# Up half of a feed-forward block: two features at a time as seven products, four of them split into seven again

## What was changed

The blocks are now taken two at a time: block n and block n + 11, n from 1 to 10. Their four groups of 128 columns form one weight matrix, the column halves being the two blocks. The seven outer products are each twice as wide (gate and up of 128 columns). Products 1, 4 and 5 are done whole, as 2 x 4 matmuls over 512 tokens. Products 2, 3, 6 and 7 are each done by seven smaller products in turn, each of them two matmuls over 256 tokens. VectorE makes the inner sums of tokens once, those of weights for each pair, and combines the inner results; ScalarE copies the whole products 1 and 4, the corner of each split one, and does the SiLUs. PSUM is in two sets of four banks, used in turn by successive products. The space of `h` holds the inner operands meanwhile, so the gated rows are stored to a DRAM tensor and loaded again before the down part, tile by tile of 128 tokens (`hv`). VectorE's code for the pairs is written out ten times where it was a loop.

The diff, cut: the lines taken out (the loop over single blocks on each engine) are those of the kernel above and are left out.

```diff
+    hv, tmp, ht = A.at(24576, NT, FF_T, P), A.at(47104, 4, 512), A.at(16384, KD, T)
     s1, s2, s4 = A.at(2048, 4, 512), A.at(0, 4, 512), A.at(4096, 4, 512)
     a11, a12, a21, a22 = xt[:, 0:4, 0:512], xt[:, 4:8, 0:512], xt[:, 0:4, 512:T], xt[:, 4:8, 512:T]
     s3 = a21
...
+    raw = {(i, j): A.at(8192 + 1024 * (2 * i + j), 4, 2 * P) for i in range(2) for j in range(2)}
+    t1, t2, t3, t4 = A.at(6144, 4, 2 * P), A.at(7168, 4, 2 * P), raw[0, 1], A.at(46080, 4, 2 * P)
+    LEFTS = (a11, a12, s2, s1, s3, s4, a22)
+    RIGHTS = (raw[0, 0], raw[1, 0], t2, t1, t3, raw[1, 1], t4)
+    SPLIT = (2, 3, 6, 7)
+    inner = [[A.at(o + 512 * q, 2, 256) for q in range(3)] for o in (24576, 26112, 35840, 37376)]
+    ring = [[A.at(12288 + 1024 * r + 256 * q, 2, P) for q in range(4)] for r in range(2)]
+    e1, e5, part, u = (A.at(38912 + 1024 * q, 4, 256) for q in range(4))
+    za, zb = A.at(43008, 6, 256), A.at(44544, 6, 256)
+    corners = [A.at(48512 + 256 * q, 256) for q in range(2)]
+    results_in = (za, e5, za, zb)
+    all_ps = g.ps.rearrange("p a n -> p (a n)")
+    h_dram = nc.dram_tensor("hidden_dram", (FF_T, P, T), F32).ap().rearrange("r p t -> p r t")
...
+    N = FF_T // 2 - 1
+    SLOT = {2: 0, 6: 1, 4: 2, 5: 3, 7: 4, 1: 5, 3: 6}
+    Q11, Q22, Q12, Q21 = range(1, 5)
...
+        def set_of(n, q):
+            return (7 * (n - 1) + q - 1) % 2
+        def vector_of(n, q):
+            return all_ps[:, 2048 * set_of(n, q):2048 * set_of(n, q) + 7 * 256].rearrange("p (a t) -> p a t", t=256)
+        def flat_of(n, q):
+            return all_ps[:, 2048 * set_of(n, q):2048 * set_of(n, q) + 1024].rearrange("p (a t) -> p a t", t=256)
...
+            def load(n, i, j):
+                f = n + j * K
+                sp.dma_start(raw[i, j][:, :, 0:P], wg(f)[:, 4 * i:4 * i + 4, :]).then_inc(landed[i, j], 16)
+                sp.dma_start(raw[i, j][:, :, P:2 * P], wu(f)[:, 4 * i:4 * i + 4, :]).then_inc(landed[i, j], 16)
+            def store(n, q, i, j):
+                sp.wait_ge(hid, 4 * (n - 1) + q)
+                sp.dma_start(h_dram[:, n + j * K, i * 512:(i + 1) * 512], results_in[q - 1][:, 0:2, :].rearrange("p a t -> p (a t)")).then_inc(kept[q - 1], 16)
+            def bring_low(t):
+                for j in range(2):
+                    sp.dma_start(hv[:, t, j * K:j * K + K - 1, :], h_dram[:, j * K:j * K + K - 1, t * P:(t + 1) * P]).then_inc(back[t], 16)
...
+            for i, j in ((0, 0), (1, 0), (0, 1), (1, 1)):
+                load(1, i, j)
             load_low(1, 1, 1, b11)
...
+            for j in range(4):
+                sp.wait_ge(hidden, j + 1)
+                sp.dma_start(h_dram[:, K * (j // 2), (j % 2) * 512:(j % 2 + 1) * 512], tmp[:, j, :]).then_inc(first_out, 16)
+            for n in range(1, N):
+                sp.wait_ge(pm, groups_done(n, 1))
+                sp.wait_ge(outer_made, 4 * (n - 1) + 1)
+                load(n + 1, 0, 0)
+                store(n, Q11, 0, 0)
+                sp.wait_ge(outer_made, 4 * (n - 1) + 4)
+                load(n + 1, 1, 0)
+                sp.wait_ge(pm, groups_done(n, 5))
+                load(n + 1, 0, 1)
+                store(n, Q22, 1, 1)
+                sp.wait_ge(pm, groups_done(n, 6))
+                load(n + 1, 1, 1)
+                store(n, Q12, 0, 1)
+                store(n, Q21, 1, 0)
             sp.wait_ge(g.x_away, 16 * NT)
...
+            sp.wait_ge(first_out, 64)
+            sp.wait_ge(st_a, 16 * (2 * N - 1))
+            sp.wait_ge(st_e, 16 * N)
+            sp.wait_ge(st_b, 16 * N)
+            bring_low(2)
+            bring_low(3)
+            sp.wait_ge(pm, groups_done(N, 3))
+            bring_low(0)
+            bring_low(1)
             for t in (0, 1):
                 fetch_x(t, x_low)
...
+            sp.wait_ge(pm, groups_done(N, 4))
             for t in (2, 3):
                 fetch_x(t, x_low)
...
+            sp.wait_ge(pm, groups_done(N, 5))
+            load_low(1, 1, 2, b11)
+            store(N, Q22, 1, 1)
+            sp.wait_ge(pm, groups_done(N, 6))
+            load_low(1, 1, 0, b11)
+            sp.wait_ge(pm, groups_done(N, 7))
             sp.dma_start(high, quarter(2, 1)).then_inc(b21, 16)
             for t in range(4, NT):
                 fetch_x(t, x_high)
+            store(N, Q21, 1, 0)
+            sp.wait_ge(st_e, 16 * (N + 1))
+            sp.wait_ge(st_b, 16 * (N + 1))
+            for t in range(4, NT):
+                sp.dma_start(hv[:, t, :, :], h_dram[:, :, t * P:(t + 1) * P]).then_inc(back[t], 16)
             load_piece(1, 2, 0)
             for q in (1, 2):
                 sp.wait_ge(piece_used, q)
...
+            for t in range(4):
+                sp.dma_start(hv[:, t, 0:K, :], quarter(2, 1)[:, :, t * P:(t + 1) * P]).then_inc(b21_again, 16)
...
+            def whole_product(b, q):
+                for a in range(2):
+                    for k in range(4):
+                        last = nc.tensor.matmul(g.ps[:, 4 * ((b + q - 1) % 2) + a, :], RIGHTS[q - 1][:, k, a * P:(a + 1) * P], LEFTS[q - 1][:, k, :], start=(k == 0), stop=(k == 3))
                 last.then_inc(pm, 1)
 
...
+            def split_product(it, b, q):
+                at = SPLIT.index(q)
+                to = all_ps[:, 2048 * ((b + q - 1) % 2):2048 * ((b + q - 1) % 2) + 7 * 256].rearrange("p (a t) -> p a t", t=256)
+                x, y, (i1, i2, i4), (w1, w2, w3, w4) = LEFTS[q - 1], RIGHTS[q - 1], inner[at], ring[at % 2]
+                top, low_k = slice(0, 2), slice(2, 4)
+                def product(p, left, right):
+                    for k in range(2):
+                        last = nc.tensor.matmul(to[:, SLOT[p], :], right[:, k, :], left[:, k, :], start=(k == 0), stop=(k == 1))
+                    return last
+                product(1, x[:, top, 0:256], y[:, top, 0:P])
+                product(2, x[:, low_k, 0:256], y[:, low_k, 0:P])
+                product(3, i4, y[:, low_k, P:2 * P])
+                pe.wait_ge(inner_made, it * 8 + (4 * (b - 1) - 3 + at))
+                product(6, i2, w2)
+                product(5, i1, w1)
+                product(7, x[:, top, 256:512], w3)
+                product(4, x[:, low_k, 256:512], w4).then_inc(pm, 1)
+            credit(pe, pm, 2)
+            with pe.Fori(1, N // 2 + 1) as it:
                 for b in range(2):
...
+                    c = b - 1
+                    pe.wait_ge(rb0, it * 64 + 32 * c)
+                    pe.wait_ge(hidden, 2)
+                    pe.wait_ge(combed, it * 8 + (4 * c - 1))
+                    whole_product(b, 1)
+                    pe.wait_ge(rb2, it * 64 + 32 * c)
+                    pe.wait_ge(hidden, 4)
+                    pe.wait_ge(x_summed, 1)
+                    pe.wait_ge(combed, it * 8 + 4 * c)
+                    split_product(it, b, 2)
+                    pe.wait_ge(x_summed, 2)
+                    pe.wait_ge(outer_made, it * 8 + (4 * c - 2))
+                    pe.wait_ge(whole, it * 4 + (2 * c + 1))
+                    split_product(it, b, 3)
+                    pe.wait_ge(outer_made, it * 8 + (4 * c - 3))
+                    pe.wait_ge(combed, it * 8 + (4 * c + 1))
+                    whole_product(b, 4)
+                    pe.wait_ge(x_summed, 4)
+                    pe.wait_ge(outer_made, it * 8 + (4 * c - 1))
+                    pe.wait_ge(combed, it * 8 + (4 * c + 2))
+                    whole_product(b, 5)
+                    pe.wait_ge(rb3, it * 64 + 32 * c)
+                    pe.wait_ge(x_summed, 3)
+                    pe.wait_ge(whole, it * 4 + (2 * c + 2))
+                    split_product(it, b, 6)
+                    pe.wait_ge(x_summed, 5)
+                    pe.wait_ge(outer_made, it * 8 + 4 * c)
+                    pe.wait_ge(joined, it * 14 + (7 * c + 4))
+                    split_product(it, b, 7)
...
+                    pe.wait_ge(combed, combos_made(N, 6))
...
+            act.wait_ge(first_out, 64)
+            def take_whole(n, q, to):
+                act.wait_ge(pm, groups_done(n, q))
+                nc.scalar.activation(to, flat_of(n, q), ACT.Copy).then_inc(whole, 1)
+            def take_corner(n, q):
+                act.wait_ge(combed, combos_made(n, q) - 2)
+                act.wait_ge(pm, groups_done(n, q))
+                nc.scalar.activation(corners[SPLIT.index(q) % 2], vector_of(n, q)[:, SLOT[1], :], ACT.Copy).then_inc(corner, 1)
+            def gates(n, q, what):
+                act.wait_ge(joined, sums_made(n, what))
+                both = results_in[q - 1][:, 0:2, :]
+                nc.scalar.activation(both, both, ACT.Silu).then_inc(gated, 1)
+            for n in range(1, N + 1):
+                act.wait_ge(joined, sums_made(n - 1, "u2"))
+                take_whole(n, 1, e1)
+                take_corner(n, 2)
+                gates(n, Q11, "q11")
+                take_corner(n, 3)
+                act.wait_ge(st_e, 16 * n)
+                take_whole(n, 4, e5)
+                if n == N:
+                    act.wait_ge(hid, 4 * (N - 1) + Q11)
```

(241 more changed lines are left out.)

7 lines of the change are left out of this document (removed).

## The program it belongs to

```python
D_MODEL = 1024; SEQ = 1024; D_FF = 2816

def swiglu(h, w_gate, w_up, w_down):
    return (jax.nn.silu(h @ w_gate) * (h @ w_up)) @ w_down
```

## Where the time went without the edit

| | us |
|---|---|
| median of three runs | 5073.75 (5069.47 to 5075.91) |
| the profiled execution's own time | 5070.03 |
| its span, first to last instruction | 5068.2 |
| PE busy (matmul) over the span | 4953.8 (98%) |
| DVE busy | 2805.4 (55%) |
| ACT busy | 837.8 (17%) |
| products of the up part on PE (L1467) | 480.8, from 1379.7 to 1860 |

### One profiled run, no edit

One profiled execution on the slowest core, in us unless ns is written; L12 is line 12 of the kernel. 1 busy time (PEld: TensorE's weight loads), 2 busy tenths in 40 slices (PEclk: granted clock), 3 DMA queues, 4 the chain that ended last, 5 costly groups with the idle time before them and its releaser, 6 DMA issues. The chain is left out here.

```text
span 5068.2 us, 66523 instructions
## 1 busy us (share of the span) xinstructions
PE 4953.8 (98%) x25575; PEld 3314.0 (65%) x25575; DVE 2805.4 (55%) x4932; ACT 837.8 (17%) x1622; POOL 70.4 (1%) x96
## 2 busy tenths in 40 slices
PE   8999999999999999999999799999999999999998
PEld 4545556755444444447666595969778696969695
DVE  3434445545333333463566475756667576757686
ACT  3611211133100000161445100000000000000010
POOL 0000000000000000000000000000000000000110
PEclk9999999999999999999999799999999999999999
DMA  5145032411211122343222253553545455545575
GB/s 207 42 154 172 25 108 97 163 41 62 63 41 45 47 87 102 129 141 120 100 80 75 96 200 139 178 177 143 180 151 196 143 185 180 189 171 200 176 283 218
DMA packets 363934, 672.30 MB, mean 133 GB/s; under 512 B 18344, under 2 KB 142315, under 8 KB 361578
## 3 DMA queue, kind: packets, MB, share of 16 engines
q1 hardware_dynamic: 349416, 619.78, 35.2%
q0 software_dynamic: 9920, 36.19, 2.0%
q10 hardware_dynamic: 4290, 12.11, 0.6%
HBM read 564.20 MB, written 103.82 MB: 132 GB/s over the span
## 5 line engine op out<-in xcount | busy, mean ns | idle before, releaser
L4669 PE MATMUL psum<-arena 128*128 128x128 f32 (+2 forms) x10752 | 1237.1, 277 | 4.5 <-issue 3.6
L4669 PEld LDWEIGHTS psum<-arena 128*128 128x128 f32 x10752 | 1226.9, 192 | 8.5 <-issue 8.5
L4648 PE MATMUL psum<-arena 128*128 128x512 f32 x1568 | 689.7, 596 | 2.3 <-DVE arena L4261 1.8
L4378 DVE TENSOR_TENSOR arena<-arena 128x1024 f32<-128x1024 f32 x448 | 539.5, 1224 | 64.3 <-issue 40.3
L4648 PEld LDWEIGHTS psum<-arena 128*128 128x128 f32 x1568 | 292.7, 190 | 362.3 <-issue 356.6
L1467 PE MATMUL psum<-arena 128*128 128x512 f32 x1120 | 480.8, 592 | 0.0
L1467 PEld LDWEIGHTS psum<-arena 128*128 128x128 f32 x1120 | 213.2, 190 | 267.4 <-issue 267.4
L1517 PE MATMUL psum<-arena 128*128 128x512 f32 x616 | 265.0, 592 | 0.0
L2016 PE MATMUL psum<-arena 128*128 128x256 f32 (+1 forms) x968 | 239.6, 408 | 1.4 <-PEq L112 1.4
L4553 ACT ACTIVATE arena<-psum 128x288 f32<-128x288 f32 (+1 forms) x112 | 44.4, 397 | 1166.0 <-PE psum L4669 1126.7
L4669 PE MATMUL psum<-gate_row,arena 128*128 128x128 f32 (+2 forms) x1792 | 221.2, 277 | 4.8 <-DVE arena L4445 4.8
(11 more groups left out here) (625 smaller groups left out, 5741.9 us busy)
## 6 DMA issues: line engine op xcount, KB each, us to landing
arena<-in_moe_w_gate SPq DMA_DIRECT2D x112, 1024.0 KB, 7.1
arena<-in_moe_w_up SPq DMA_DIRECT2D x112, 1024.0 KB, 7.3
arena<-in_moe_w_down SPq DMA_DIRECT2D x112, 1024.0 KB, 5.2
y_dram<-zeros SPq DMA_DIRECT2D x1, 23040.0 KB
x_dram<-arena SPq DMA_DIRECT2D x32, 512.0 KB, 4.4
arena<-in_ab_w_in SPq DMA_DIRECT2D x7, 2048.0 KB, 9.0
arena<-z_dram SPq DMA_DIRECT2D x8, 1664.0 KB, 7.4
arena<-in_c_w_in SPq DMA_DIRECT2D x6, 2048.0 KB, 12.9
```

The costliest lines, as they stand in the source:

```text
L4378: V.tensor_tensor(to, left, right, ALU.subtract).then_inc(t_up, 1)
L4648: return nc.tensor.matmul(g.ps[:, bank, :], left, right, start=(i == 0), stop=(i == STEPS - 1))
L4669: last = nc.tensor.matmul(g.ps[:, bank, f * HT:f * HT + N // 2], right[:, k, f * P:(f + 1) * P], left[:, k, 0:N // 2], start=(k == 0), sto ...
```

## Expected

The prediction took TensorE to bound the up part. From 5073.75 us it took 32 for fewer columns, added 1 for stalls and 2 for a late down part: about 5045 us, range 5035 to 5064.

## On the chip

Change in run time: -0.66%.

| | before | changed |
|---|---|---|
| median, us | 5072.19 (4 runs) | 5038.41 (4 runs, 5036.56 to 5041.99) |
| ratio, 95% interval | | 0.9934 [0.9922, 0.9946] |
| span of the profiled execution, us | 5068.2 | 5036.5 |
| stretch of the products of the up part, us | 480.6 | 447.7 |
| idle of TensorE in it, us | 0.0 | 0.0 |

A forecast was written before the change was run, and what follows sets the result against it.

The forecast's parts named there:

- TensorE bound the stretch: Up part: TensorE's products take 480.8 us with 0.0 idle before them, so columns taken from it are time.
- Ten pairs of blocks: Up part's products: ten pairs cost 452 us, or 446 us with narrow matmuls at exactly half; 29 to 34 us removed, say 32.
- The upper price: Up part's products: 452 us for ten pairs, at 0.429 us per record over 512 tokens and 0.219 over 256.
- VectorE was to fit: Up part, each pair: VectorE's work fits in TensorE's 45 us, with little room at the end of product 6.
- 1 us of stalls in all: End of product 6: VectorE needs 5.0 of the 6.0 us before TensorE wants that PSUM set; 1 us of stalls in all.
- The sum of 33 us of VectorE's work per pair: Up part: VectorE's operations over 1024, 512 and 256 columns come to near 33 us of TensorE's 45 per pair.
- The down part was to start 2 us late: End of up part: last down weights queue behind the rows' return from DRAM, so the down part starts 2 us late.
- The forecast's rate for the rows: Rows' return before the down part: 5.2 MB in 512-byte packets, 32 ns each on one engine, 21 us over 16 engines.
- The way to a loss: Up part: VectorE misses TensorE's deadlines, 4 us lost per pair, end 5 us late, 5087 us; chance of slower 0.07.
- 3 us more in waits: Up part and its end: 1 us of TensorE stalls on VectorE plus 2 us of late start of the down part.

## Review

### Why the forecast of a gain held, and where its terms were off

The forecast was 5045 us, range 5035 to 5064. Measured were 5038.41, inside the range but near its lower end.

The main cause of the 33.8 us (5072.19 to 5038.41 us) is the number of columns that TensorE runs in the up part of the feed-forward. That engine works without a pause there, before and after. The change does four of the seven products with seven eighths of their columns, and the stretch of products falls from 480.6 to 447.7 us, by 32.9 us. With an eighth small product put back into each split one, and nothing else undone, the stretch takes 482.3 us and the kernel 5074.01 us, 1.0004 times [0.9994, 1.0013] the kernel before. The other 0.9 us between the medians lies within the spread of the runs (5036.56 to 5041.99).

**The forecast had TensorE bound the stretch, so that columns are time.** Right. The groups of products have 0.0 us idle in both traces.

**Ten pairs of blocks were to cost 446 to 452 us, so that 29 to 34 us go, say 32.** Right, 447.7 and 32.9 measured. The upper price was too high, because the pace of a narrow matmul had been read from busy time over count (184.3 / 840 = 0.219 us, in another stage). Read in the same way, the changed kernel gives 0.219 again (245.0 / 1120). A group's busy time holds the end of its last record, which nothing follows in that group. In the groups of the changed kernel 245.0 and 209.3 sum to 454.3 us, more than the 447.7 us in which they ran. From starts alone: a record over 512 tokens took 480.6 / 1120 = 0.4291 us, and one over 256 took (447.7 - 480 x 0.4291) / 1120 = 0.2158 us, 0.503 of the wide one. The Trainium skill, "TensorE: Matmul & The Clock Gate", section "Back-to-back issue gap", gives 262 cycles for 256 columns against 518 for 512 with the array at 2.4 GHz, or 0.506; the trace agrees nearly, with 0.503. Halving the width cost 1.4 us over the ten pairs (1120 x 0.0013), so 32.9 of the 34.3 us that an eighth of four products' columns is worth (160 x 0.4291 / 2) came in.

**VectorE was to fit, tight only at the end of product 6, with 1 us of stalls in all.** The place was right, the term was not: TensorE lost nothing. VectorE has to make weight sums, gate and combine product 6 while product 7 runs. That was put at 5.0 of 6.0 us and took 4.8 (1601.52 to 1606.34). The last read of those banks ended at 1606.34 us and the next pair's first product started at 1607.36. How much room that is was measured by filling it: two more operations, which pushed the combining back by 2.27 us, lengthened a pair by 1.44 us on average, so about 0.83 us were free. The same two operations where VectorE stood idle for 2.67 us left the stretch at 447.7 us. The sum of 33 us of VectorE's work per pair was about right too: 318.16 us busy in 447, or 31.8 a pair. It could be worked out ahead since the durations did not depend on stride or broadcast: an operation over 512 columns took 689 ns before and 688 to 692 now. The Trainium skill, "VectorE: DVE Perf Modes", in the section on the TRN2 errata, gives (N + 151) / 0.96 ns for a float32 `tensor_tensor` over N columns: 691 ns at 512, and, as an estimate by that formula, 1224 at 1024. The groups of the changed kernel have 688 to 692 and 1221 to 1226 where they count ten or more.

**The down part was to start 2 us late behind the rows' return from DRAM.** That did not happen: it starts at once. The forecast let the last piece of down weights wait behind the return and gave no working for the 2 us. The queue had almost drained by 1823.3 us, 2 us before that piece was issued at 1825.38; the piece landed about 5.1 us after its issue, some 0.7 us before it was needed at 1831.23. The forecast's rate for the rows was too low as well, 253 GB/s where some 290 were measured (see the last section). That alone does not make 2 us: it adds 2.6 us to the 5.2 MB, so by this estimate the queue would have drained by about 1825.9, still ahead of about 1827, when the piece began to move. The return of the upper tokens cost nothing either: the down part's 28 steps begin and end 268.3 us apart in both traces (1860.3 to 2128.6, 1831.2 to 2099.5).

**The way to a loss, VectorE missing its deadlines by 4 us a pair.** It did not happen. The trace of the changed kernel has no wait of TensorE on VectorE in the ten pairs. But the margin is only about 0.83 us per pair, and the test that went beyond it by 1.44 us in nine pairs cost 13.0 us.

**The total.** Forecast were 32 us less in the products and 3 us more in waits. Measured were 32.9 less and 0. The gain of 33.8 us was 4.8 more than the 29 forecast: 3 of it are the waits, 0.9 the products, and 0.9 lies outside the stretch, within the spread of the runs.

### What to carry to other kernels

Where TensorE is at 100% of a stretch at full clock, a scheme that trades its columns for VectorE work pays nearly all of the columns (32.9 of 34.3 us here, with matmuls half as wide), as long as each read of a PSUM set ends before the next product that wants it. Check this place by place, by adding up VectorE's operations between one product's end and the next claim on its banks: 12.4 us of loss or none depended on where the same two operations stood. Take the pace of a matmul from starts of long runs, not from a group's busy time over its count.

### What the runs showed of the hardware

The DMA queue moved 512-byte packets at a steady 290 GB/s or so when it was kept full (up to 349 at the start of each batch), and the model tiles of x, in packets of 4 KB, at about 400. This is the stretch from 1796 to 1818 us of the changed kernel in 40 slices, the return of the rows first and x last:

```profile
GB/s 18 168 179 306 349 345 290 292 288 292 289 292 287 293 288 294 286 198 12 118 123 202 330 344 338 289 290 290 291 294 301 290 291 288 292 298 324 401 400 402
```

From the share of busy time in a lightly loaded stretch (32 ns a packet) the forecast's estimate had been 253 GB/s. The Trainium skill, "DMA: Bandwidth & Descriptors", Specifications, names 512 bytes as the least size for line rate; here such packets still ran at about 0.72 of what 4 KB ones did (290 / 400). The two differ in layout too: the packets of one feature block lie 4 KB apart in DRAM and those of one partition's blocks 512 KB apart, while a packet of x is a whole row. So how much of the gap is the size alone was not tested.

Code that the edits do not touch moved by more than the smaller effects told of here. The first matmul of the feed-forward stage started at 1352.1 us in the profiled execution of the kernel before and at 1356.0 in that of the changed one; with two VectorE operations more inside the stage it started at 1357.0 or 1354.7, depending on where they stood, though all ahead of the stage is the same. These are single executions, so whether the code's place or the execution makes the difference is open. So a difference of a few microseconds is read from the stretch itself: it took 447.7 us in the changed kernel and in the one with the two operations in an idle place, whose spans differ by 2.7 us.
